# Output products of the prompt rows inside the sampled attention's steps, pages turned by VectorE, 64-row score tiles

## The diff under test

In `attend_sample` VectorE turns the pages in blocks of 32x32 straight from SBUF to SBUF, and the queries are spread to match (`spread`). A score product now contracts 64 partitions into 32 columns and 256 outputs, two row groups by four column groups, so that a step has 72 of them; the weights come out in half as many transposes and ScalarE puts them in place with eight copies. Gathers go slot by slot over 10 slots in place of 12. Each step also holds one unit of the output projection: 128 prompt rows by 512 columns, eight products, the residual added by VectorE and the sum stored in `mid`. `project_output` loads these sums, routes the eight prompt tiles first, and forms products for the tile of 24 sampled and meta rows alone, at the end. A few small operations merge the two halves of the softmax at the end of `attend_sample`.

```diff
+    SLOT = 10
     W = HEADS
+    Q = 32
+    CB = CL // Q
+    HB = CB // 2
+    HC = HB * Q
...
-        lat = s.sb("as_lat", [P, 3, 4, R * CL])
-        rop = s.sb("as_rop", [P, 3, 4, R * ROPE])
-        ropq = s.sb("as_ropq", [P, 2, R, P])
-        spare = lat[:, 2].rearrange("p b n -> p (b n)")
-        wukT = spare[:, 0:KD * CL].rearrange("p (j n) -> p j n", j=KD)
-        cT = s.sb("as_cT", [P, 2, 9, BANK])
-        pr = s.sb("as_p", [P, 2 * BANK])
-        pT = s.sb("as_pT", [P, R, P])
+        place = s.sb("as_place", [P, 2])
+        qlat = s.sb("as_qlat", [P, 2, NS, 2, W])
+        qrb = s.sb("as_qrb", [P, 2, 4, 2, W])
+        q4 = s.sb("as_q4", [P, CB + 1, NS, 2, W])
+        lat = s.sb("as_lat", [P, SLOT, R * CL])
+        rop = s.sb("as_rop", [P, SLOT, R * ROPE])
+        wukT = lat[:, SLOT - 1, :].rearrange("p (j n) -> p j n", j=KD)
+        latT = s.sb("as_latT", [P, 2, 4, R, HC])
+        ropT = s.sb("as_ropT", [P, 4, R * ROPE])
...
+        def spread(copy, blocks):
+
+            for y in blocks:
+                into = slice(Q * y, Q * y + Q)
+                for x in range(4):
+                    of = slice(Q * x, Q * x + Q)
+                    copy(q4[into, x:CB:4, :, y % 2, :], qlat[of, :, :, 0, :])
+                last = copy(q4[into, CB, :, y % 2, :], k.q0T[NOPE:QK].rearrange("p h b -> p b h"))
+            return last
...
+                def put(u):
+                    b, t = divmod(u, NT - 1)
+                    sp.wait_ge(oadded, u + 1)
+                    sp.dma_start(d["mid"][HEAD_ROWS + t * P:HEAD_ROWS + (t + 1) * P, b * BANK:(b + 1) * BANK], ox[:, u % 2, :]).then_inc(ostored[u % 2], 16)
+
+                for u in range(UNITS):
+                    b, t = divmod(u, NT - 1)
+                    if u:
...
+                nc.gpsimd.memset(pT[:], 0.0).then_inc(pT_cleared, 1)
                 for t in range(STEPS):
-                    if t:
-                        regroup(t - 1)
-                    if t == 2:
-                        pool.wait_ge(q_made, 2)
-                    if t >= 3:
-                        pool.wait_ge(pv_done, t - 2)
                     for b4 in range(4):
-                        b = 4 * (t % 2) + b4
+                        n, b = 4 * t + b4, 4 * (t % 2) + b4
+                        y = n % SLOT
+                        if n == SLOT - 1:
+                            pool.wait_ge(q_made, 2)
+                        if n >= SLOT:
+                            pool.wait_ge(pv_done, (n - SLOT) // 4 + 1)
                         at = bass.IndirectOffsetOnAxis(ap=k.rows_of[:, t // 2, b:b + 1], axis=0)
-                        nc.gpsimd.indirect_dma_start(out=lat[:, t % 3, b4, :], out_offset=None, in_=lat_rows, in_offset=at).then_inc(pages[t % 3], 16)
-                        nc.gpsimd.indirect_dma_start(out=rop[:, t % 3, b4, :], out_offset=None, in_=rop_rows, in_offset=at).then_inc(pages[t % 3], 16)
-                regroup(STEPS - 1)
-
-            def chunk_kept(eng, g):
-
-                half, c = divmod(g, 9)
-                if c % 2 == 0:
-                    eng.wait_ge(kept_a, 5 * half + c // 2 + 1)
-                else:
-                    eng.wait_ge(kept_v, 4 * half + c // 2 + 1)
+                        nc.gpsimd.indirect_dma_start(out=lat[:, y, :], out_offset=None, in_=lat_rows, in_offset=at).then_inc(pages[y // 2], 16)
...
-                def turn(t, half):
-                    y, r0 = t % 3, 4 * half
-                    if half == 0:
-                        pe.wait_ge(pages[y], (t // 3 + 1) * (8 * 16))
-                    for c in range(9):
-                        g = 18 * t + 9 * half + c
-                        if g >= 3:
-                            chunk_kept(pe, g - 3)
-                        if g % 9 == 0:
-                            pe.wait_ge(regrouped, t + 1)
-                        for r in range(4):
-                            if c == 0:
-                                mine = ropq[:, t % 2, r0 + r, :]
-                            else:
-                                lc, b4 = divmod(c - 1, 4)
-                                mine = lat[:, y, b4, (r0 + r) * CL + lc * P:(r0 + r) * CL + (lc + 1) * P]
-                            last = nc.tensor.transpose(tp[:, g % 3, r * P:(r + 1) * P], mine, k.ident[:])
-                        last.then_inc(turned, 1)
-
                 def score(t, half):
                     q = t % 2
-                    pe.wait_ge(kept_a, 10 * t + 5 * half + 5)
-                    pe.wait_ge(kept_v, 8 * t + 4 * half + 4)
-                    if t:
-                        pe.wait_ge(expd, t)
-                    else:
-                        pe.wait_ge(new_kept, 1)
-                    nc.tensor.matmul(sc[:, half, :], qrb[:, q, :], cT[:, half, 0, :], start=True, stop=False, skip_group_check=True)
-                    for lc in range(2):
-                        for b4 in range(4):
-                            b = 4 * q + b4
-                            last = nc.tensor.matmul(sc[32 * b4:32 * b4 + W, half, :], qlat[:, lc, b * W:(b + 1) * W], cT[:, half, 1 + 4 * lc + b4, :],
-                                                    start=False, stop=(lc == 1), skip_group_check=True)
+                    pe.wait_ge(turned, 4 * t + 2 * half + 2)
+                    if half == 0:
+                        if t:
+                            pe.wait_ge(expd, t)
+                        else:
+                            pe.wait_ge(new_kept, 1)
+                            pe.wait_ge(q_spread_a, 1)
+                            pe.wait_ge(q_spread_v, 1)
+                    for cj in range(half * HB, CB + 1 if half else HB):
+                        for g in range(2):
+                            mine = slice(64 * g, 64 * g + 64)
+                            for b4 in range(4):
+                                moving = ropT[mine, b4] if cj == CB else latT[mine, half, b4, :, (cj - half * HB) * Q:(cj - half * HB + 1) * Q]
+                                last = nc.tensor.matmul(sc[Q * b4:Q * b4 + Q, g, 0:R * Q], q4[mine, cj, 4 * q + b4].rearrange("p y h -> p (y h)"), moving,
+                                                        start=(cj == 0), stop=(cj == CB))
                     last.then_inc(scored, 1)
 
                 def turn_p(t):
                     pe.wait_ge(expd, t + 1)
                     if t:
-                        pe.wait_ge(p_kept_a, t)
-                        pe.wait_ge(p_kept_v, t)
-                    for r in range(R):
-                        last = nc.tensor.transpose(pp[:, r, :], pr[:, r * P:(r + 1) * P], k.ident[:])
+                        pe.wait_ge(p_kept, t)
+                    for r2 in range(R // 2):
+                        last = nc.tensor.transpose(pp[:, r2, :], pr[:, r2].rearrange("p g e i -> p (g e i)"), k.ident[:])
                     last.then_inc(p_turned, 1)
 
                 def values(t):
-                    y = t % 3
-                    pe.wait_ge(p_kept_a, t + 1)
-                    pe.wait_ge(p_kept_v, t + 1)
+                    pe.wait_ge(p_kept, t + 1)
                     if t:
                         pe.wait_ge(acc_kept, t)
                     for r in range(R):
                         for b4 in range(4):
-                            last = nc.tensor.matmul(vp[32 * b4:32 * b4 + W, 0:CL], pT[:, r, 32 * b4:32 * b4 + W], lat[:, y, b4, r * CL:(r + 1) * CL],
+                            last = nc.tensor.matmul(vp[32 * b4:32 * b4 + 32, 0:CL], pT[:, r, b4].rearrange("p y h -> p (y h)"),
+                                                    lat[:, (4 * t + b4) % SLOT, r * CL:(r + 1) * CL],
                                                     start=(r == 0), stop=(r == R - 1))
                     last.then_inc(pv_done, 1)
 
+                def project(u, chunks):
+                    b, t = divmod(u, NT - 1)
+                    if chunks[0] == 0:
+                        pe.wait_ge(omix_loaded, 16 * (u + 1))
+                        if u >= 2:
+                            pe.wait_ge(oadded, u - 1)
+                    for c in chunks:
+                        if t == 0 and c % 2 == 0:
+                            pe.wait_ge(ow_loaded[c // 2], 16 * (b + 1))
+                        last = nc.tensor.matmul(tw[:, u % 2, :], omix[:, c, :], ow[:, c, :], start=(c == 0), stop=(c == KD - 1))
+                    if chunks[-1] == KD - 1:
+                        last.then_inc(omade, 1)
+
+                new_token()
                 for t in range(STEPS):
-                    turn(t, 0)
-                    if t:
-                        turn_p(t - 1)
-                    else:
-                        new_token()
-                    turn(t, 1)
                     score(t, 0)
                     score(t, 1)
-                    if t:
-                        values(t - 1)
-                turn_p(STEPS - 1)
-                values(STEPS - 1)
-
+                    project(t, range(0, 5))
+                    turn_p(t)
+                    project(t, range(5, KD))
```

(225 more changed lines are left out.)

221 lines of the change are left out of this document (108 added, 113 removed).

## The program it belongs to

```python
# sampled attention, per page, online softmax over (m, l, acc)
c, kr = cache_kv_latent[pages], cache_k_rope[pages]          # 256 and 32 wide
s = (einsum('bshc,bpc->bshp', q_lat, c) + einsum('bshr,bpr->bshp', qr, kr)) * MLA_SCALE
m_new = maximum(m, s.max(-1)); corr = exp(m - m_new); p = exp(s - m_new[..., None])
l = l * corr + p.sum(-1)
acc = acc * corr[..., None] + einsum('bshp,bpc->bshc', p, c)
...
x = x + (sigmoid(gm) * o_mla + sigmoid(gg) * o_gdn) @ w_out   # prompt and sampled rows
hf = rms_norm(x, norm_ffn)
eid, ew = hier_route(hf, w_group, b_group, w_router, b_router)
x = x + moe_experts(hf, eid, ew, w_gate, w_up, w_down)
```

## Baseline

| what | before |
|---|---|
| median of 3 runs | 2643.1 us (2636.36 to 2643.4) |
| profiled execution: its span | 2634.8 us |
| PE busy, DVE busy, ACT busy in the span | 2423.4, 1170.0, 857.8 us |
| `attend_sample`, first to last TensorE instruction | 1644.1 to 1971.2 us |
| first to last output product of `project_output` | 1981.5 to 2128.2 us |
| DMA traffic from 1700 to 1950 us | 247 GB/s, 16 engines 65% busy |

### Profiler output for the unedited kernel

One profiled execution on the slowest core, in us unless ns is written; L12 is line 12 of the kernel. 1 busy time (PEld: TensorE's weight loads), 2 busy tenths in 40 slices (PEclk: granted clock), 3 DMA queues, 4 the chain that ended last, 5 costly groups with the idle time before them and its releaser, 6 DMA issues. The chain is left out here.

```text
span 2634.8 us, 48106 instructions
## 1 busy us (share of the span) xinstructions
PE 2423.4 (92%) x19566; PEld 1899.0 (72%) x19566; DVE 1170.0 (44%) x2273; ACT 857.8 (33%) x1783; POOL 659.4 (25%) x705
## 2 busy tenths in 40 slices
PE   6999999999799999699999998899989959999991
PEld 5999999999688888445666665666653538888871
DVE  6375664332257776335555555444442441111115
ACT  5157741141123232225455554344421111111112
POOL 0220000011145555133333331444420120010103
PEclk9999999999789999799999999899999969999996
DMA  4572233334344533310000000767636038999876
GB/s 144 167 241 72 89 104 105 112 127 142 104 131 114 150 96 95 113 45 25 26 25 26 25 25 20 274 238 279 242 120 226 33 119 287 320 329 319 320 278 218
DMA packets 184202, 390.22 MB, mean 148 GB/s; under 512 B 35489, under 2 KB 127045, under 8 KB 163118
## 3 DMA queue, kind: packets, MB, share of 16 engines
q1 hardware_dynamic: 148509, 236.82, 27.3%
q0 software_dynamic: 35504, 150.71, 15.7%
HBM read 306.54 MB, written 89.85 MB: 150 GB/s over the span
## 5 line engine op out<-in xcount | busy, mean ns | idle before, releaser
L136 PE MATMUL pi_acc<-hT_hi,pi_w_hi 128*128 128x352 f32 (+1 forms) x1152 | 378.3, 328 | 0.0
L136 PE MATMUL pi_acc<-hT_lo,pi_w_hi 128*128 128x352 f32 (+1 forms) x1152 | 371.3, 322 | 0.0
L136 PE MATMUL pi_acc<-hT_hi,pi_w_lo 128*128 128x352 f32 (+1 forms) x1152 | 371.3, 322 | 0.0
L136 PEld LDWEIGHTS pi_acc<-hT_hi,pi_w_hi 128*128 128x128 f32 x1152 | 217.2, 189 | 4.0 <-issue 3.8
L136 PEld LDWEIGHTS pi_acc<-hT_lo,pi_w_hi 128*128 128x128 f32 x1152 | 217.0, 188 | 4.0 <-issue 3.8
L136 PEld LDWEIGHTS pi_acc<-hT_hi,pi_w_lo 128*128 128x128 f32 x1152 | 216.9, 188 | 0.0
L1657 PE MATMUL at_sc<-at_keyT,at_qT 96*128 96x512 f32 (+5 forms) x480 | 161.1, 443 | 3.2 <-POOL at_qT L1587 2.3
L1913 ACT ACTIVATE at_p<-at_sc,at_nm 16x16 f32<-16x16 f32 (+5 forms) x144 | 100.7, 699 | 155.4 <-DVE at_nm L1776 154.3
L2704 PEld LDWEIGHTS ex_gu<-ex_xT,wg 128*128 128x128 f32 x1056 | 132.8, 201 | 19.7 <-issue 19.7
L1774 DVE TENSOR_REDUCE at_mx<-at_sc 16x1 f32<-16x16 f32 (+5 forms) x144 | 101.3, 704 | 95.8 <-PE at_sc L1661 94.8
L2429 PE MATMUL po_acc<-po_w,po_mix 128*128 128x512 f32 (+1 forms) x288 | 128.5, 600 | 10.3 <-DMA po_w<-w_out 10.3
(11 more groups left out here) (498 smaller groups left out, 4624.2 us busy)
## 6 DMA issues: line engine op xcount, KB each, us to landing
wg<-w_gate SPq DMA_DIRECT2D x33, 1024.0 KB, 6.0
wu<-w_up SPq DMA_DIRECT2D x33, 1024.0 KB, 8.2
wd<-w_down SPq DMA_DIRECT2D x33, 1024.0 KB, 8.6
pi_piece<-w_in SPq DMA_DIRECT2D x64, 384.0 KB, 3.4
expert_out<-pi_zero POOLq DMA_DIRECT2D x33, 512.0 KB, 12.0
expert_out<-ex_y SPq DMA_DIRECT2D x33, 512.0 KB, 8.6
projT<-pi_xr POOLq DMA_DIRECT2D x24, 524.0 KB, 3.2
convT<-pi_yn POOLq DMA_DIRECT2D x24, 512.0 KB, 2.9
```

The costliest lines, as they stand in the source:

```text
L136: last = nc.tensor.matmul(out, lhs[a], rhs[b], start=(start and i == 0), stop=(stop and i == 2))
```

## Expected

TensorE was taken to bound both touched stages, VectorE's chain the routing afterwards; 8 us net from the attention and about 68 us from projection and routing make 76 us off 2643: 2567 us, range 2530 to 2606.

## On the chip

Run time went down by 2.8%.

The kernel after takes 2568.9 us (2567.3 to 2570.7, four runs) against 2642.7 us (2636.4 to 2643.4): a ratio of 0.972, 95% interval 0.970 to 0.974. The span of the profiled execution is 2569.1 us, that of before 2634.8 us.

What follows compares the result with a forecast made beforehand.

Steps and rivals of the forecast that it cites:

- Both stages were bound by TensorE before: Sampled attention and output projection with routing: TensorE busy for all of 1700 to 1950 us and 2000 to 2128 us.
- A step of 17.5 us, from a sum of TensorE's work of 17 us: Sampled attention: TensorE's work sums to 17 us; with gathers close to the limit, 17.5 us a step instead of 18.45.
- page turns left TensorE: Attention step: two page turns of about 3.8 us each and the rope turns, some 8.9 us, leave TensorE.
- Eight score products run abreast: Attention scores: 144 short instructions, eight abreast, need 3.9 us; issue and weight loads hold them near 5 us.
- VectorE has room: Attention step: turning 9,216 elements per partition at 0.94 ns takes 8.7 us, with the rest 12, so it fits.
- Late pages as the strongest way to slower: Attention: serial row groups (scores 8 us) and late gathers make a step 23 us, kernel 2655 us; slower overall 0.03.
- The longer start and end of the attention, about 7 us: Sampled attention outside its sixteen steps: a longer start and end cost about 7 us.
- 8 us a prompt tile in routing, small tile in series, 68 us saved: Routing: VectorE's chain bounds eight tiles at about 8 us; they end near 2040 us, small tile near 2060; saves about 68.
- The small tile's products at a lowered clock: End of the routing stage: the small tile's products take 14 us or more at a lowered clock, in series.
- The attention's 14.8 us: Whole sampled attention: sixteen steps save 15 us, longer start and end cost about 7, so 8 us net saved.

## Looking back

### Why the prediction was right in time, and wrong in what holds a step

The main cause of the measured gain is that the output products of the 1,024 prompt rows left the routing stage and cost next to nothing where they went. That stage fell from 193.5 to 132.7 us, 60.8 us of the 65.7 us between the two profiled spans. In the attention's steps the products add 0.3 us (16.87 us a step without them, 17.15 with them), although they are 7 us of TensorE work; the whole attention stage takes 316.1 us with them and 310.5 without. With the page turns on VectorE alone, and the projection as before, the kernel took 2622 us, so that half is worth some 15 us (ratio 0.9943).

- *Both stages were bound by TensorE before: right.* It was busy for all of 250 us and of 128 us in them.
- *A step of 17.5 us, from a sum of TensorE's work of 17 us: the size was right (17.15 us), the reason only half.* This is the step that failed. TensorE is busy for 15.6 us of a step, so its work does nearly fill it as built. But the prediction took scores (5), a unit of eight output products (7), values (3.6) and small parts as the only thing that sets the length. By that sum a step without the unit has 10 us of TensorE work and is held by VectorE's 12. Without the unit it takes 16.87 us; with seven of the unit's eight products left out, 17.77 (17.3 without one step that waits for `w_out`). What the sum left out is the order of a step. Before, weights were turned and multiplied a step later, beside the turning of pages, and TensorE never waited. Now scores, maximum, exponential, turned weights, ScalarE's copies and values of the same step follow each other. Without the unit TensorE waits 2.5 us for the exponential and 3.1 us for the copies, its granted clock falls to 0.76 in the mean, and values take 6.5 us instead of 3.7. The unit of 7 us fills most of these 5.6 us of waiting and gives back 2.9 us of clock. Products without any traffic, put in the same places, made the step 0.5 us shorter, not 7 us longer. So two limits lie near each other: this round without the unit (16.87 us), and TensorE's work with the unit in it (15.6 us). Some 8.4 us of page turns left TensorE (8.9 forecast), and only 1.6 us of them were ever seen as time (18.45 to 16.87).
- *Eight score products run abreast: right.* Sixty-four score instructions take 1.96 us, and 64 values instructions with as many columns, four tiles side by side, 3.66. The Trainium skill, "TensorE: Matmul & The Clock Gate", section "The mechanism" of Part 3, says that tiles in different row and column groups of the array work at the same time; the trace agrees.
- *VectorE has room: right.* It is busy for 11.8 us of a step (12 forecast). A turn of 2,048 elements takes 2.27 us, 1.11 ns each where 0.94 was assumed. The Trainium skill, "Vector Engine (DVE) Microarchitecture Reference", section 3.8, has the 32x32 transpose sustain one element per cycle and lane. The trace fits a steady rate: 2,048 elements take 2.27 us and 512 take 0.67, which is 1.04 ns for each further one. The six turns of a step add up to 10.4 us where 8.7 were forecast.
- *Late pages as the strongest way to slower: they did not come in.* VectorE waits 4.7 us a step for pages, but it costs little: with two more slots, and no unit, that wait vanished and the kernel went from 2622 to 2619 us; with the rope keys' gathers left out of the whole change after the first ten slots (a ninth of the gathered bytes) it took 2562.5 us. The whole change with more slots was not run.
- *The longer start and end of the attention, about 7 us: measured 6.0.* (316.1 - 16 x 17.15 = 41.7 us outside the steps, 35.7 before.)
- *8 us a prompt tile in routing, small tile in series, 68 us saved: 7 us too much.* The tiles were right: 65.2 us from the first one's turn to the end of the eighth, where 65 were forecast. What the sum put at nothing is the stage's start: the first turn begins 11.6 us in, and 7.7 us of that are VectorE's wait for the router's small loads. Before, this wait lay beside the first output products. The small tile's products took 16.7 us of the 20 left for them, so the last one ends 93.5 us after the stage's start instead of the 85 us that 2060 us meant. The attention's 14.8 us, where 8 were forecast, made up for it. The two misses cancel, and the closeness of the total to 2567 us is partly luck.
- *The small tile's products at a lowered clock: right.* They take 16.7 us at the end, at a granted clock of 0.59 in the mean from 2000 to 2060 us, during which VectorE waits 21 us. Placed among the prompt tiles they let the kernel run in 2551.0 us.

Not settled: how much of the 0.8 us a step that the unit's traffic, additions and stores cost is due to each. One step, in which TensorE waits for the second half of `w_out`, takes 21.2 us, and without it the mean is 16.86; but with the small tile's products moved, far behind the attention, that step took 18.6 us and the mean was 17.15 again. Nor is it settled whether the DMA engines, at a share of 0.95, would hold a shorter step, or what the units would cost inside the steps of before; neither was tried.

### What to carry to other kernels

Work moved from a busy engine is worth only what the next chain lets through: after taking 8 us from TensorE's step, trace the round of scores, softmax and values once through all engines before calling the rest free. If that round has waits, try independent products in them; here they cost nothing and kept TensorE's clock up. And when work leaves the head of a stage, look at which loads it had hidden. A large wait on another engine (here VectorE for pages, 4.7 us a step) is no bottleneck until a kernel without it is faster.

### What the runs showed of the hardware

Adding eight products of 0.86 us each to a step shortened it, from 16.87 to 16.37 us: they filled most of 5.6 us of waits, the mean granted clock rose from 0.76 to 1.00, and 64 values instructions took 3.66 us instead of 6.5. The same was seen in routing: 16 products of 36 columns took 3.61 us in a stretch with a granted clock of 0.59, and 1.98 us right behind 8.9 us of dense products. The DMA engines ran at a share of 0.95 and 345 GB/s for 200 us; a step was 0.8 us longer there than at 0.74 and 277 GB/s, without the unit's loads, additions and stores.
